# A wide expert pass, a gather in halves and another order of the tail in a decoder step

**Profile.** One profiled execution on the slowest core, in us unless ns is written; L12 is line 12 of the kernel. 1 busy time (PEld: TensorE's weight loads), 2 busy tenths in 40 slices (PEclk: granted clock), 3 DMA queues, 4 the chain that ended last, 5 costly groups with the idle time before them and its releaser, 6 DMA issues.

```text
span 1344.2 us, 17202 instructions
## 1 busy us (share of the span) xinstructions
PE 1289.4 (96%) x6701; PEld 689.2 (51%) x6701; DVE 395.5 (29%) x1064; ACT 229.6 (17%) x423; POOL 21.3 (2%) x50
## 2 busy tenths in 40 slices
PE   7999999999999999999999999999999999999997
PEld 5876777887343443434444343443434344343466
DVE  2423632225223322223322222232222332222245
ACT  2322322113111110111121111102111111111123
POOL 2000120000000000000000000000000000000000
PEclk9999999999999999999999999999999999999998
DMA  9632475932999999999999999999999999999920
GB/s 265 215 103 86 158 249 206 344 157 75 413 419 422 427 429 428 429 429 428 429 428 429 428 429 428 429 429 429 428 429 427 429 429 429 429 428 429 422 84 33
DMA packets 71540, 468.19 MB, mean 348 GB/s; under 512 B 6638, under 2 KB 40732, under 8 KB 46164
## 3 DMA queue, kind: packets, MB, share of 16 engines
q1 hardware_dynamic: 65968, 456.42, 82.5%
q0 software_dynamic: 2544, 9.08, 2.0%
q10 hardware_dynamic: 2996, 2.26, 0.6%
HBM read 461.91 MB, written 5.83 MB: 348 GB/s over the span
## 4 chain that ended last, share of the span: by engine, by line
PE 90%; DVE 5%; DMA 2%; issue 2%; ACT 1%; DVEq 0%; POOL 0%; SPq 0%; ACTq 0%
PE bank L804 52%; PE bank L578 16%; PE bank L819 7%; PE bank L839 4%; DVE hT L1325 3%; PE bank L911 2%; PE bank L812 2%; DMA out_dram<-ring 1%; DVE regC L1300 1%; DMA ring<-in_w_up_dram 1%; DVE regC L1317 1%; PE bank L825 0%; PE bank L598 0%; PE bank L753 0%; PE bank L930 0%
## 5 line engine op out<-in xcount | busy, mean ns | idle before, releaser
L804 PE MATMUL bank<-ring,regC 128*64 128x512 f32 x3168 | 709.6, 604 | 8.5 <-DVE hT L1325 7.4
L804 PEld LDWEIGHTS bank<-ring,regC 128*64 128x64 f32 x3168 | 225.9, 139 | 440.7 <-issue 435.0
L1300 DVE TENSOR_TENSOR regC<-bank,biasT 128x512 f32<-128x512 f32 x66 | 45.4, 688 | 662.4 <-PE bank L812 662.4
L578 PE MATMUL bank<-regA,ring 128*128 128x264 f32 x896 | 210.7, 392 | 0.0
L578 PEld LDWEIGHTS bank<-regA,ring 128*128 128x128 f32 x896 | 168.6, 191 | 36.4 <-issue 5.6
L1325 DVE TENSOR_TENSOR hT<-hT,bank 128x264 f32<-128x264 f32 x272 | 98.2, 424 | 48.1 <-PE bank L839 48.1
L819 PE MATMUL bank<-regC,regB 128*128 128x128 f32 (+1 forms) x864 | 101.2, 277 | 0.0
L819 PEld LDWEIGHTS bank<-regC,regB 128*128 128x128 f32 x864 | 97.8, 192 | 5.9 <-issue 5.9
L1652 ACT ACTIVATE regD<-bank 128x512 f32<-128x512 f32 x66 | 39.4, 597 | 253.0 <-PE bank L804 253.0
L839 PE MATMUL bank<-regE,regD 64*128 64x264 f32 x544 | 78.7, 408 | 0.7 <-ACT regD L1661 0.7
L839 PEld LDWEIGHTS bank<-regE,regD 64*128 64x128 f32 x544 | 46.9, 186 | 37.9 <-issue 32.3
(11 more groups left out here) (278 smaller groups left out, 583.4 us busy)
## 6 DMA issues: line engine op xcount, KB each, us to landing
ring<-in_w_up_dram SPq DMA_DIRECT2D x66, 2048.0 KB, 18.2
ring<-in_w_down_dram SPq DMA_DIRECT2D x66, 2048.0 KB, 20.8
ring<-in_w_gate_dram SPq DMA_DIRECT2D x66, 2048.0 KB, 15.3
ring<-in_w_in_dram SPq DMA_DIRECT2D x28, 1024.0 KB, 5.4
out_dram<-ring POOLq DMA_DIRECT2D x9, 512.0 KB, 5.2
ring<-in_state_gla_dram POOLq DMA_DIRECT2D x8, 512.0 KB, 5.0
ring<-in_w_o_dram SPq DMA_DIRECT2D x4, 1024.0 KB, 7.1
ring<-in_w_ple_gate_dram SPq DMA_DIRECT2D x2, 2048.0 KB, 18.9
```

Of the source, the lines that this page charges most:

```text
L578: ins = mm(zbank((kind, f))[:, 0:T], front[s][:, k, half * P:(half + 1) * P], rhs[:, k, :], start=(k == 0), stop=(k == KT - 1))
L804: ins = mm(bank[b][n * CAP:(n + 1) * CAP, :], lhs(k + i), by_k[s][:, i, n * 512:(n + 1) * 512], start=(k + i == 0), stop=(k + i == KT - 1))
L1300: return v.tensor_tensor(out, v_in, bias.to_broadcast([P, HALF, 2, CAP]), ALU.add)
```

**Timings so far.**

| | us |
|---|---|
| three runs | 1342.54, 1345.36, 1346.42; median 1345.36 |
| the profiled execution | 1345.91 |
| its span in the profile | 1344.2 |
| first weight matmul of the loop | at 334.9 |
| end of the last weight matmul | at 1295.2 |
| from there to the end of the span | 49.0 |
| PE, DVE, ACT busy | 1289.4, 395.5, 229.6 |
| DMA in all | 468.19 MB |

**Reference program.**

```python
logits = x @ w_router + b_router              # 32 experts
top_v, top_i = lax.top_k(logits, 4); wts = softmax(top_v)
# each expert e, on the tokens that chose it:
g = minimum(x @ w_gate[e] + b_gate[e], 7.0)
u = clip(x @ w_up[e] + b_up[e], -7.0, 7.0)
y = ((u + 1.0) * (g * sigmoid(1.702 * g))) @ w_down[e] + b_down[e]
h = h + sum_over_the_four(wts * y)
h = h + sigmoid(rms_norm(h, norm3_g) @ w_ple_gate) * (p @ w_ple_proj)
return rms_norm(h, final_g)
```

**Patch.**

**The wide pass.** After counting, VectorE finds the expert with most tokens and exchanges it with the one in position 14 (`WIDE`): the order list, counts, ranks, biases and weights (`swap_columns`). The list starts at expert 16, so that the first two, whose loads don't wait for it (`ROT`, `EARLY_EXPERTS`), are 16 and 17. SP reads each further expert's number from the list. Pass 14 has 128 places: full-width matmuls into two banks, twice as many turns, and a scatter with 128 rows in pass 15. The table of overflows counts one fewer for it. The loop becomes three rounds of four, passes 12 to 16 written out, three rounds of four, passes 29 to 31 written out.

**The halved gather.** Each pass gathers half of the features for the next pair, into one of two `xe`; VectorE builds Ssel at the head of every first pass of a pair.

**The tail.** ScalarE scales each tile of n3T right after its last addition; gate products take the features in that order (`LAST_ADDED`); the sum of squares is taken in the middle of the third tile; y3T is turned tile by tile, into six banks, as tiles come; its last squares are a group of their own. Loads of b_gate, b_up and b_down come in two halves for the rotated list.

The core of the diff, other lines left out:

```diff
+WIDE = 14
+PEELED = 2
...
+                    load_expert(sp.value_load(order_i[0:1, bass.ds(i * UNROLL + (early + u), 1)], min_val=0, max_val=E - 1),
+                                early + u, i)
...
-            def gather(width):
-                for f in range(KT):
+            def gather(halves, places=slice(0, P)):
+                width = places.stop - places.start
+                for f in [i * HALF + j for i in halves for j in range(HALF)]:
...
+            def wide_pass(chunks):
+                def weights(banks, lhs, c0, c1):
+                    for s, loaded, value, k in chunks(c0, c1):
+                        pe.wait_ge(loaded, value)
+                        for i in range(HALF):
+                            for n in range(2):
+                                ins = mm(bank[banks[n]][:, :], lhs[:, k + i, :], by_k[s][:, i, n * 512:(n + 1) * 512],
+                                         start=(k + i == 0), stop=(k + i == KT - 1))
+                        ins.then_inc(chunk_used, 1)
...
+                weights(ROWS_WIDE, tokens, 0, 2)
+                pe.wait_ge(main.y_ready, WIDE + 1)
...
+                turn_wide(2 * WIDE + 1)
+                weights(ROWS_WIDE, tokens, 2, 4)
+                pe.wait_ge(main.g_ready, WIDE + 1)
+                turn_wide(2 * WIDE + 2)
+                pe.wait_ge(main.selected, WIDE + SELECTED[0])
+                pe.wait_ge(main.added, WIDE * KT + KT)
+                gather((0, 1))
+                turn_selection(main)
+                pe.wait_ge(main.mid_ready, WIDE + 1)
+                weights(DOWN_WIDE, gs_wide, 4, 6)
...
+                gathers = [(own,)] if q < E - 1 else []
...
+            link(v.max(most[:, :], cnt[:, EARLY_EXPERTS:E]))
+            link(v.max_index(most_at[:, :], most[:, :], cnt[:, EARLY_EXPERTS:E]))
...
+                    if pair_of(q)[1] == 0 and q < E - 1:
+                        dve.wait_ge(main.gathered, j + 1)
...
+                            select_pair(j + 2)
                     gate_step(main, j, bass.ds(j, 1))
-                    if u % 2 == 1:
-                        select_pair(j + 1)
...
-            for f in range(KT):
-                v.tensor_scalar(n3T[:, f, :], hTv[:, f, :], vec(2 * KT + f), None, ALU.mult).then_inc(h2_ready, 1)
...
+            for n, f in enumerate(LAST_ADDED):
+                act.wait_ge(extra.added, n_extra * KT + (n + 1))
+                a(n3T[:, f, :], hTv[:, f, :], ACT.Copy, scale=vecT[:, 2 * KT + f:2 * KT + f + 1]).then_inc(h2_ready, 1)
```

More of the change, by code:

```diff
@@ L147, in hybrid_step @@
         regE = sb("regE", [P, max(2 * D + H * T, (KT + 2) * T + MAX_OV * E)])
+        order, order_i = sb("order", [P, E]), sb("order_i", [P, E], I32)
+        most, most_at = sb("most", [P, 8]), sb("most_at", [P, 8], U32)
+        swap, swap_i = sb("swap", [P, 2 * KT]), sb("swap_i", [P, 1], I32)
+        rk_upper = sb("rk_upper", [P, NB + 1])
         w00 = sb("w00", [NS, MH])
@@ L826, in turn_selection, with scatter @@
                 ins.then_inc(ps.gathered, 1)
-            def scatter(ps, n, parity, pairs, rows_copied=None):
+            def scatter(ps, n, parity, pairs, rows_copied=None, wide=False):
                 if pairs[0] == 0:
@@ L845, in expert_pass @@
+            def expert_pass(ps, j, pair, own, chunks, parity, *gathers, wide_back=False):
                 pe.wait_ge(ps.xe_ready, j + 1)
-                tokens = lambda k: xe[:, k, own]
+                tokens = lambda k: xe[pair][:, k, own]
                 weights_step(ps, GATE_ROWS, tokens, chunks(0, 2))
@@ L867, in _ @@
             pe.wait_ge(pair_ready, 1)
-            gather(P)
+            gather((0, 1))
             pe.wait_ge(main.selected, 1)
@@ L913, in _ @@
                 ins.then_inc(gate_done, 1)
-                if f == 1:
-                    pe.wait_ge(sq_added, 1)
-                    mm(bank[4][:, 0:T], ones[:, :], sqT[:, 0, :], start=True, stop=True).then_inc(rms_done, 1)
-            pe.wait_ge(ysq_added, KT - 1)
+            for f in range(KT):
+                pe.wait_ge(h3_ready, f + 1)
+                if f == KT - 1:
+                    pe.wait_ge(ysq_added, KT - 2)
+                    for b, rows, t0 in BLOCKS:
+                        mm(bank[5][0:rows, b:b + 1], sqT[:, 0, t0:t0 + rows], ones[:, 0:1], start=(b == 0), stop=False,
+                           skip_group_check=True)
+                i, j = divmod(f, HALF)
+                for b, rows, t0 in BLOCKS:
+                    if j == 0 and YROW_BANKS[b][i] in GATE_BANKS:
+                        pe.wait_ge(gate_pre, HALF + GATE_BANKS.index(YROW_BANKS[b][i]) + 1)
+                    ins = turn(bank[YROW_BANKS[b][i]][0:rows, j * P:(j + 1) * P], y3T[:, f, t0:t0 + rows], ident[:, :])
+                    if j == HALF - 1:
+                        ins.then_inc(yrow_done, 1)
@@ L919, in _ @@
+            pe.wait_ge(ysq_ready, KT)
             for b, rows, t0 in BLOCKS:
[L920 removed]
+                ins = mm(bank[5][0:rows, b:b + 1], sqT[:, KT - 1, t0:t0 + rows], ones[:, 0:1], start=False, stop=True,
+                         skip_group_check=True)
             ins.then_inc(y_stat, 1)
[L922 to L931 removed]
@@ L1637, in _, with gathered_out @@
                 pw_out(f)
-            def gathered_out(ps, item, parity, width=0):
+            def gathered_out(ps, item, parity, pair, halves, places=slice(0, P)):
                 act.wait_ge(ps.gathered, item + 1)
-                if width:
-                    for i in range(2):
-                        a(xe[:, i * HALF:(i + 1) * HALF, 0:width],
-                          bank[GATHER_BANK + i][:, 0:HALF * width].rearrange("p (f c) -> p f c", f=HALF), ACT.Copy)
+                width = places.stop - places.start
+                for i in halves:
+                    a(xe[pair][:, i * HALF:(i + 1) * HALF, places],
+                      bank[GATHER_BANK + i][:, 0:HALF * width].rearrange("p (f c) -> p f c", f=HALF), ACT.Copy)
                 a(SWT[parity], bank[SELECT_BANK][:, 0:T], ACT.Copy).then_inc(ps.xe_ready, 1)
```

282 lines of the change are left out of this document (213 added, 69 removed).

**Outcome.** New time over old: 0.9685, so faster.

The changed kernel takes **1301.8 us** (median of four runs, 1300.9 to 1303.7) against 1344.0 (1341.9 to 1346.4) for the kernel before, a ratio of 0.9685 with a 95% interval of 0.9665 to 0.9705. The forecast was 1304 with a range of 1291 to 1316. In a later comparison five more runs gave 1302.1, a ratio of 0.9689 (0.9674 to 0.9704). The profiled execution took 1301.1 us, its span 1299.3.

The account below looks back on a forecast made before the run. TensorE set the pace, with DMA hidden right behind; after the change DMA ends the passes: 1252.5 + 1.0 (wide pass) + 4.5 (blocks) = 1258, + 44.6 tail + 1.7 = 1304.3 profiled, 1304 us as median; range 1291 to 1316.

Parts of the forecast that it names:

- The hidden second bound: Expert passes: TensorE sets the pace before, with DMA's weight queue hidden right behind; after, DMA is later by 11 us.
- Passes of 27.5 and a wide pass of 54 us: TensorE's expert passes: 27.5 us for both narrow kinds; 54 us for the wide one, with wide matmuls at 0.432 us.
- Where TensorE waits: TensorE waits for ring chunks in passes 12, 13 and the last four, 1 to 2 us each, 8 to 15 in all.
- The steps ahead of the loop: Before the loop: VectorE's added 30 or so small steps and register load, some 8 us, fit its idle 12.18 us: free.
- The end of the passes: End of the expert passes: 1252.5 if DMA never pauses, 1258 us with its losses, instead of 1295.2.
- DMA's losses: Weight queue: 1.0 us lost in the wide pass, 4.5 us to 15 more program blocks at 0.3 each.
- The tail: After the passes: 44.6 us instead of 49.0, from -2.0 start, -1.9 half clock, -1.0 outputs, +0.5 handover and branch.
- The prediction's estimate from that page: DMA rate: at a 435 GB/s fabric ceiling, 186 chunks take 15 us less and TensorE's 1241 would decide.
- (A): Expert passes: DMA is no bound, 428 GB/s is only what TensorE asks for; 1287 us, chance 0.14.
- (B): Wide pass: it drains the queue, each us past 54 lengthens the end; 5 to 12 us, 1309 to 1316, chance 0.18.
- (C): Passes waiting for weights: TensorE falls to half clock, up to 27 us a pass; 1331 or 1358 us, chance 0.03.
- (D): Expert passes: an overflow stays and a 33rd pass runs; 1304 + 30 = 1334 us, chance 0.02.

Follow-up runs that it names:

- The cut of bytes: Half the rows of each second w_down chunk loaded in the loop not loaded: 1288.9 us on the changed kernel, 1345.4 against 1343.7 on the kernel before.
- the cut kernel: Changed kernel with half the rows of the second w_down chunk not loaded for 30 of 32 experts: 1288.9 us, 12.9 less than the changed kernel.
- the head: Changed kernel with only the start of the old tail (scaling on VectorE, features in order, sum of squares after the second tile): 1303.9 us.
- position 22: Changed kernel with the wide pass in position 22 instead of 14: 1307.8 us.
- six passes written out: Changed kernel with six passes written out on either side of the wide pass instead of two: 1304.3 us.
- its cut: Kernel before with half the rows of the second w_down chunk not loaded for every load in its loop: 1345.4 us against 1343.7.
- both old heads: Changed kernel with the whole old tail, 1308.7 us, and with only its start (scaling on VectorE, features in order, earlier sum of squares), 1303.9 us.

**Why the prediction was right, point by point.**

**The hidden second bound.** Right, and the step that carried everything. The cut of bytes shows it from both sides: worth 0 before, 12.9 after. TensorE's line without the queue ends at 1243.1 (the cut kernel; 1241 in the prediction), the queue ends the passes at 1255.6.

**Passes of 27.5 and a wide pass of 54 us.** Right: 27.50 and 53.65. The wide matmuls take 13.93 / 32 = 0.435 us each (0.432 from the nearest row), and the one uncovered wait, ScalarE's copies, is 1.3 (1.4). The prediction's 1.9 us that TensorE gains on DMA in a pass is 29.37 - 27.50 = 1.87.

**Where TensorE waits.** Right in sum, 11.4 us (8 to 15; 0.6 of it in the first pass), and nearly in place: passes 11 to 13 and 27 to 31, 0.65 + 0.91 in a full one, where I had put 12, 13 and the last four. The steps ahead of the loop were free, as said: its first weight matmul starts at 334.4 us, 334.9 before.

**The end of the passes.** 1255.6 against 1258, and the failing term is DMA's losses: 5.5 us in the sum (1.0 in the wide pass, 15 blocks at 0.3), 3.0 measured in the stretch that counts, 1.0 to 1.6 of it in the wide pass, the rest for 12 blocks. So it is the blocks that were priced about twice too high. Their number was nearly right (14 more, 15 in the sum), and 0.3 is what the next five cost; but the price came from dips in the first round, and the blocks of the changed kernel cost 0.12 to 0.17 each. With 3.0 the same sum gives 1252.5 + 3.0 = 1255.5.

**The tail.** 43.7 against 44.6. The earlier start is 4.09 - 1.98 = 2.1 (2.0), the half clock the rest of the head's 3.8, 1.7 (1.9), the outputs 1.5 (1.0); the 0.5 for ScalarE's handover wasn't there (0.73 us of idle time ahead of the last scatter, 0.70 before).

**The total.** Passes 2.4 lower and tail 0.9 lower: the profiled execution is 3.2 below the 1304.3 of the sum. The queue ran at 428 GB/s through the loop, 4.894 us a chunk. The Trainium skill gives two levels for it ("DMA: Bandwidth & Descriptors", Specifications), a fabric ceiling of 435 GB/s and about 358 per core from HBM. The trace's 428 is over the second and just under the first, which as a ceiling it does not contradict. The prediction's estimate from that page, 15 us less at 435, did not carry its conclusion: its own sum would then end the passes at 1258 - 15 = 1243, still behind TensorE's 1241.

**The rivals.** (A) falls by the cut. (B), a wide pass that drains the queue, is there at 1.0 to 1.6 us and no more; moved to pass 6 it costs 11 us. (C), half clock in waiting passes, did not come: the kernel with the halved gather alone waits 41 times, up to 0.9 us, and its granted clock is 1.00 throughout the loop, as in the changed kernel. The price of 1.7 us for one fall was right, but its place was wrong: it comes behind the 1.70 us wait for VectorE in the last pass, and only in some executions. That a wait of this length does not always bring the clock down could be read before: the prediction's own 17.39 us at full clock stand behind the same wait for VectorE as its 19.08, as the chain of before shows:

```profile
469.76 1.44 DVE hT L1325 x4
471.25 17.39 PE bank L804 x80
```

Of the 16 waits of 1.54 us in that trace nine were followed by a granted clock of 0.76 to 0.79 over the next 7 us, seven by 1.00. (D) falls: 62 bias additions, two in each of 31 narrow passes, and the wide one.

**What the parts are worth.** With the old tail throughout: neither part 1344, the halved gather alone 1332.5, the wide pass alone about 1339 (1333.6 and the 5.3 us of the old tail; an estimate, not run as such), both 1308.7. Alone they bring 12 and 5, together 35. Only the two bounds side by side could show that; adding gains part by part would have missed 18 us.

**What to carry over.**

When two engines are both nearly full, ask which one waits, and then how far behind the other is; the time from issue to landing, against that of one transfer alone, says how deep the hidden queue is, while the busy share said nothing here: it was 1.01 in the kernel before, where DMA set no pace, and 1.01 with the halved gather alone, where it did. Price each part of a change against both lines and take the later one, since two parts that are each worth little can be worth much together. A stretch in which one engine pauses is free where the other's lead has just run out, and dear where the buffer is full or where no work is left to use up the lead it gives.

**What the runs showed of the hardware.**

A queue of weights that never runs empty keeps a pace that does not vary: 58.73 us for every two passes, twelve chunks of 2 MB, 4.894 us each, for 500 us on end. Waits of TensorE of up to 0.9 us, 41 of them, never brought the granted clock down. Longer ones did at times. The wait of 1.54 us in the loop of the kernel before did so in nine of 16 passes. The wait of 1.70 us in the last pass did in three profiled executions (old tail, position 22, six passes written out: w_down at 8.77 to 8.78 us) and did not in six (7.09), the changed kernel's two among them. A gap of 2.04 us ahead of the gate products did in four (before, its cut and both old heads: 9.04 to 9.05 us for 32 matmuls) and did not in the kernel with the halved gather alone (7.36). A wait of 1.5 to 2 us is thus a risk of 1.7 us, and not a sure cost.
